# Two more chunks of the up projection in seven block products, their weight sums earlier, and a weight split two units later

**Trace summary.** How to read it: one execution, slowest core, us unless ns; L and a number is a source line. 1 busy time by engine, 2 the same in 40 slices (tenths; PEclk the granted TensorE clock), 3 DMA queues, 4 the chain that set the end, 5 groups by cost and what they waited for, 6 DMA issues and landing times.

```text
span 1518.1 us, 27986 instructions
## 1 busy us (share of the span) xinstructions
PE 1462.5 (96%) x11573; PEld 1285.6 (85%) x11573; DVE 1092.5 (72%) x1556; ACT 732.6 (48%) x1203; POOL 23.3 (2%) x20
## 2 busy tenths in 40 slices
PE   8999999999998999999999899999989999999998
PEld 7988778889998999999777667768667999998876
DVE  5556557885766888888776776686688888885444
ACT  5343443433234446666344455546645555554353
POOL 0000000000000000000000020000000000000000
PEclk9999999999998999999999999999999999999999
DMA  5155124545851234654765122110113233322222
GB/s 187 59 208 205 44 89 140 162 151 180 323 220 57 84 105 141 183 178 138 231 210 173 67 68 94 56 36 29 39 45 112 84 112 112 112 98 84 92 89 84
DMA packets 49230, 185.25 MB, mean 122 GB/s; under 512 B 5456, under 2 KB 5712, under 8 KB 37712
## 3 DMA queue, kind: packets, MB, share of 16 engines
q1 hardware_dynamic: 47952, 181.30, 35.2%
q10 hardware_dynamic: 1152, 2.16, 0.4%
HBM read 167.71 MB, written 15.73 MB: 121 GB/s over the span
## 4 chain that ended last, share of the span: by engine, by line
PE 77%; DVE 12%; ACT 6%; issue 3%; DMA 1%; ACTq 0%; POOL 0%; DVEq 0%; SPq 0%
PE ps L741 15%; PE ps L743 14%; PE ps L742 14%; PE ps L1722 4%; PE ps L1720 4%; PE ps L1721 4%; PE ps L1252 3%; PE ps L1254 3%; PE ps L1253 3%; DVE t L2582 3%; ACT t L1771 2%; PE ps L777 1%; PE ps L778 1%; PE ps L779 1%; PE ps L1426 1%
## 5 line engine op out<-in xcount | busy, mean ns | idle before, releaser
L741 PE MATMUL ps<-t 128*128 128x258 f32 (+3 forms) x1728 | 566.0, 328 | 20.9 <-DVE t L2582 6.5
L743 PE MATMUL ps<-t 128*128 128x258 f32 (+3 forms) x1728 | 554.9, 321 | 0.0
L742 PE MATMUL ps<-t 128*128 128x258 f32 (+3 forms) x1728 | 554.3, 321 | 0.0
L741 PEld LDWEIGHTS ps<-t 128*128 128x128 f32 x1728 | 327.2, 189 | 65.9 <-issue 19.3
L743 PEld LDWEIGHTS ps<-t 128*128 128x128 f32 x1728 | 326.6, 189 | 26.4
L742 PEld LDWEIGHTS ps<-t 128*128 128x128 f32 x1728 | 327.4, 189 | 23.2
L2582 DVE TENSOR_TENSOR t<-t 128x1024 fp32r<-128x1024 f32 (+2 forms) x107 | 175.9, 1643 | 175.0 <-ACT t L1771 174.8
L1771 ACT ACTIVATE t<-t 128x1024 fp32r<-128x1024 f32 (+2 forms) x107 | 148.8, 1391 | 157.6 <-PE ps L743 144.8
L1720 PE MATMUL ps<-t 128*128 128x256 f32 x504 | 140.6, 279 | 0.1
L1722 PE MATMUL ps<-t 128*128 128x256 f32 x504 | 140.5, 279 | 0.0
L1721 PE MATMUL ps<-t 128*128 128x256 f32 x504 | 140.5, 279 | 0.0
(11 more groups left out here) (349 smaller groups left out, 2216.9 us busy)
## 6 DMA issues: line engine op xcount, KB each, us to landing
t<-in_W SPq DMA_DIRECT2D x74, 1024.0 KB, 4.8
t<-in_W SPq DMA_DIRECT2D x74, 512.0 KB, 3.6
t<-in_W SPq DMA_DIRECT2D x115, 256.0 KB, 3.6
up_sums<-t SPq DMA_DIRECT2D x13, 1024.0 KB, 4.8
t<-up_sums SPq DMA_DIRECT2D x28, 256.0 KB, 4.9
t<-up_sums SPq DMA_DIRECT2D x12, 512.0 KB, 5.3
t<-in_W SPq DMA_DIRECT2D x4, 644.0 KB, 3.9
t<-in_XT ACTq DMA_DIRECT2D x8, 264.0 KB, 7.8
```

The source lines that it names most:

```text
L741: pe.matmul(out, wh, xh, start=first, stop=False)
L742: pe.matmul(out, wh, xl, start=False, stop=False)
L743: return pe.matmul(out, wl, xh, start=False, stop=last)
```

**Starting point.**

| what | value |
|---|---|
| median of 3 runs | 1520.8 us (1520.04 to 1522.89) |
| profiled execution | 1519.94 us, span 1518.1 us |
| TensorE (PE) busy | 1462.5 us, 96% |
| VectorE (DVE) busy | 1092.5 us, 72% |
| ScalarE (ACT) busy | 732.6 us, 48% |
| chain that ended last | PE 77%, DVE 12%, ACT 6%, issue 3%, DMA 1% |
| DMA, up_sums<-t | 13 issues of 1024.0 KB |

**Task.**

```python
proj = xn @ w_in[layer]                        # q, k, v of two attentions, f, two gates
o_a = forgetting_attention(...)                # the first attention
o_b = stick_breaking_attention(...)            # the second one
mixed = (sigmoid(g_a) * (o_a @ w_o_fox) + sigmoid(g_b) * (o_b @ w_o_sb)) @ w_out
h = h + rms_norm(mixed, gain1)
u = causal_depthwise_conv(rms_norm(h, gain2) @ w_up, conv_w, conv_b)
u_gate, u_val = jnp.split(u, 2, axis=-1)
ffn = (gelu(u_gate) * u_val) @ w_down
```

**Change tried.** The number of plain chunks falls from nine to seven, and that of chunks in seven products rises from 13 to 15. Two of the weight sums are made while the first attention's values are computed, five in its units, and three of the other eight around the second gates, where it was five; the five others are made in the output projection. The split of the first gate chunk moves from unit 14 of the first attention to unit 16. The making of the block inputs starts two steps earlier, and at the border to the seven products some copies on ScalarE and VectorE change places with the gelu and the gated product.

```diff
...
 PLAIN_BANKS = (1, 2, 5, 6, 0, 3, 5, 6)
 
-PLAIN_UP = 9
+PLAIN_UP = 7
 FAST_UP = 22 - PLAIN_UP
...
         _at += _n
 
-FOX_SUMS = 5
-SUM_UNITS = {2: 0, 3: 1, 5: 2, 6: 3, 8: 4}
+FOX_SUMS = 7
+SUM_UNITS = {2: 2, 3: 3, 5: 4, 6: 5, 8: 6}
 
...
             for n in range(2, AT["ga", 0] + 2):
                 weights(n)
-                if n == 7:
+                if n == 6:
                     sums_load(0)
                     sums_load(1)
-                if n == 9:
+                if n == 7:
                     sums_store(0)
-                if n == 10:
                     sums_store(1)
                     sums_load(2)
                     sums_load(3)
-                if n == 11:
+                if n == 9:
                     sums_store(2)
+                if n == 10:
                     sums_store(3)
                     sums_load(4)
-                if n == 12:
+                    sums_load(5)
+                if n == 11:
                     sums_store(4)
+                    sums_store(5)
+                    sums_load(6)
+                    sums_store(6)
             for n in range(18):
...
                 weights(n)
                 if n == 24:
-                    sums_load(5)
-                    sums_load(6)
-                for i in [n - 21] if 26 <= n < 34 else []:
+                    sums_load(7)
+                    sums_load(8)
+                for i in {26: (7,), 27: (8,), 28: (9,), 31: (10, 11), 32: (12,), 33: (13, 14)}.get(n, ()):
                     sums_store(i)
...
                 name, c, i, parts = FILL_A[f]
                 if part == 0:
-                    if chunk_starts(f):
+                    if chunk_starts(f) and f < 14:
                         split(AT[name, c] + 1)
+                    if f == 16:
+                        split(AT["ga", 0])
                 elif name == "vb":
...
                     up_high(0, 1)
                 first_tap(2 * i)
-                if i == 3:
+                if i == 2:
                     for k in range(5):
                         b_high(k)
-                if i == 4:
+                if i == 3:
                     for k in range(5, 8):
                         b_high(k)
-                if i in (6, 7):
-                    turn_high(i - 6)
+                if i in (5, 6):
+                    turn_high(i - 5)
                 first_tap(2 * i + 1)
+                if i == PLAIN_UP - 1:
+                    up_keep(0, 0)
+                    up_high(0, 2)
                 gelu(i)
-            up_high(0, 2)
             turn_high(2)
...
                     gelu(i - 1)
                     first_tap(2 * i - 1)
-                up_keep(f, 0)
+                    up_keep(f, 0)
                 if more:
...
                     dv.tensor_tensor(ct[32:40, :], cs, ct[0:8, :].bitcast(F), ALU.subtract).then_inc(S["f_d"], 1)
                 evac_v(0, i)
+                if i in (2, 4):
+                    up_sums(i // 2 - 1)
                 if i == 6:
...
                 name, c, i, parts = FILL_A[f]
                 if part == 0:
-                    if chunk_starts(f):
+                    if chunk_starts(f) and f < 14:
                         split(AT[name, c] + 1)
+                    if f == 16:
+                        split(AT["ga", 0])
                 elif name == "vb":
...
                 if f % 2 == 0:
                     split(AT["ga", 0] + f // 2 + 1)
-                    if f >= 22:
-                        up_sums(f // 2 - 6)
+                    if 22 <= f < 28:
+                        up_sums(f // 2 - 4)
                 fill_b(f)
...
             for c in range(4):
                 split(AT["wout", c] + 1)
-                if c < 3:
-                    up_sums(10 + c)
+                if c in (0, 2):
+                    up_sums(10 + 3 * c // 2)
                 for i in range(2):
                     j = 2 * c + i
+                    if i == 1 and c < 3:
+                        up_sums((11, 12, 14)[c])
                     if j % 2 == 0:
...
                 if j >= 2 and part == 0:
                     gated(i - 1)
-                if j == 5:
+                if j == 3:
                     for k in range(5):
                         z_tile(k)
-                if j == 7:
+                if j == 5:
                     for k in range(5, 8):
...
                     for k in range(3):
                         b_low(k)
-                if j == 9:
+                if j == 7:
                     for k in range(3, 8):
                         b_low(k)
-                if j in (11, 13):
-                    turn_sum(j - 11)
-                    turn_sum(j - 10)
-                if j == 15:
+                if j in (9, 11):
+                    turn_sum(j - 9)
+                    turn_sum(j - 8)
+                if j == 12:
                     turn_low(0)
...
                     up_low(f, 3)
                 taps(2 * i - 1)
-                gated(i - 1)
                 if f == 0:
...
                     turn_low(2)
                     up_low(0, 3)
+                gated(i - 1)
+                if f == 0:
                     turn_low(3)
                 if more:
                     up_low(f + 1, 0)
```

**Effect.** The edit hardly moved the run time (+0.29%).

The changed kernel took 1523.6 us (median of 9 runs, 1522.8 to 1527.88), the kernel before 1520.4 us in runs beside it. The ratio is 1.0029, with a 95% interval of 1.0017 to 1.0040: slower by 3.2 us by the medians and 4.4 us by the ratio, where 1512 us was forecast. The profiled execution took 1527.62 us, among the slowest of the nine, with a span of 1525.8 us.

The account below looks back on a forecast made before the run. The prediction took TensorE in the up projection to bound the kernel; its terms, -2.8 -3.5 -3 +0.5 = -8.8 us, gave 1512 us, with 1506 to 1518 eight times in ten.

Parts of the forecast that it names:

- where VectorE has gaps: First attention's values: two weight sums move there into VectorE's gaps, no cost counted, within the -3 us for 405 to 415.
- The split of the first gate chunk two units later: First attention: two units later the chunk has landed, one split remains with about 1 us seen; -3.5 us.
- Fewer sums ahead of the output projection: At 405 to 415, 4.7 us short: the two units ahead of the output projection carry no sums; -3 us.
- a crowd on the DMA engines: At 405 to 415: weights, sum loads and stores crowd the DMA engines, 0.91 busy, where 40 matmuls are short, 4.7 us.
- The sums crowded into the projection itself: Output projection: the rest of the 4.7 us, beyond the -3 us counted, is kept for the sums moved there.
- 24 matmuls fewer: Up projection: two more chunks of seven products, 84 matmuls each in place of 96, save 24 matmuls; -2.8 us.
- a border to the seven products that gains nothing: Border to the seven products: VectorE about 2 us late, second bank copy still late; no net gain, perhaps 1 us lost.
- the way to a slower time: Plain chunks and border: VectorE falls behind, TensorE starves, 10 us; DMA crowd only moves into the output projection; 1524 us.

**Why the prediction was wrong.**

The forecast was 1512 us, 8.8 us faster; the kernel took 1523.6 us, 3 to 4 us slower than before. One step turned the sign.

**The step that failed: two weight sums move to the stretch where the first attention's values are computed, "where VectorE has gaps", at no cost.** The gaps are there, and the sums themselves cost nothing: with the line that issues their loads moved ahead by one weight chunk (46.37 us in place of 74.66 us) and the sums in the same place, the kernel took 1515.29 us, 0.9964 of the kernel before. What cost was a load's place in the DMA queue. The change puts both loads behind the load of weight chunk 6, which waits until the fifth value step has read its buffer. VectorE came to the first sum near 69.5 us, but its load was issued only at 74.66 us and had landed at 81.65. VectorE stood 12.1 us, with the copies that free TensorE's output banks behind that sum. TensorE stood 8.6 us for these copies and came back at a granted clock of 0.50 (1.2 GHz). The first attention began 11.2 us late. This is the main cause: put alone into the kernel before, this part took 1533.27 us, 12 to 13.5 us slower, with the same two waits of 12.1 and 8.5 us. I priced VectorE's time there and did not follow the loads to the wait ahead of them, though the wait stands in the source, and the queue's trace before the change has four weight loads spread from 36.65 to 75.9 us. The Trainium skill (PSUM — Partial Sum Buffer, "Engine vs sequencer instructions") calls VectorE's queue strict FIFO; the trace agrees, as the first bank copy began at 84.44 us, right behind the sum's four operations.

**The split of the first gate chunk two units later, -3.5 us forecast: right in direction, too large.** The wait for that chunk's DMA is gone from the chain, but the first attention became only 1.3 us shorter (127.8 to 126.5). I took all the idle time and the lower clock of 20 us around the split for the split's. In the same work after the change 1.7 of the 2.7 us idle remain and the granted clock is 0.91 as before. The profile names copies of the attention's own softmax for what remains (0.9 us on ScalarE, 0.7 us on VectorE). This part was not run alone.

**Fewer sums ahead of the output projection, -3 us forecast: right in direction, too small, and half of its reason was wrong.** The stretch from the second attention to the second normalisation fell by 5.2 us (104.4 to 99.2). In the 30 us that had lost most, 195 matmuls ended before (45, 73, 77 in 10 us each) and 242 after (78, 79, 85). The forecast named a crowd on the DMA engines, 0.91 busy there. The traces speak against it: after the change 86 matmuls ran in 10 us with the DMA engines at 1.01. They show VectorE instead: in two units its sum of 2.86 us stood between one split and the next, and both sums are gone from there. This part was not run alone either. The sums crowded into the projection itself took nothing back that shows.

**24 matmuls fewer, -2.8 us, and a border to the seven products that gains nothing: the first is right and the second nearly, but a hole was left out of the sum.** The stretch with plain chunks and seven products grew by 1.4 us (251.9 to 253.3). At the border about as much is lost as before, as forecast: the first bank copy on ScalarE is early now, and the second comes late, behind six other operations (VectorE's part was ready 0.5 us before it, so an earlier copy alone would have won little). But in the plain chunks TensorE ran 33 matmuls less in 10 us, 3.9 us, after 2.4 us of waiting for the split of up chunk 4. I had named this only as part of the way to a slower time, and not in the sum. Its cause is the order of the block inputs on VectorE and ScalarE together: with their making moved two steps later on both engines (and the loads early), the hole is gone, the border loses 9 matmuls more, and the stretch is 250.9 us for 253.1. With part of VectorE's work alone moved behind the split, the wait stays, because ScalarE's half of the split is held up too.

**How far the account closes.** With only the loads put right, the stretches up to the end of the first block's seven products differ from those before the change by +0.2, -1.3, -0.1, -5.3 and +1.2 us, together -5.3 us; the timed ratio of 0.9964 says -5.5. That is what the change is worth without the failed step, where -8.8 was forecast. In the changed kernel itself 11.2 - 1.3 - 0.1 - 5.2 + 1.4 = 6.0 us are the change's in the profiled execution, which was among the slowest; the timed runs say 3 to 4. The other 1.7 of the 7.7 us between the two profiled spans lie in the second half of the kernel, which the change does not touch. The kernel before with only the early sums also shows 668.6 us there, and so do all profiled runs of this study (668.6 or 668.7) but that of the kernel before (666.9).

**What to carry to other kernels.**

When work moves earlier on an engine, look where its operands' transfer stands in the queue that issues it, and at every wait ahead of it there: a load is no earlier than the last wait written before it. An in-order engine turns one late operand into a stop of everything behind it, so work that fills a gap may stand before a copy that frees a bank only if its data have landed by then. Before a split that two engines make in turn, look at both programs: taking work away from one of them left the wait where it was. And where a stretch with little TensorE work also has busy DMA engines, look at the chain before blaming the DMA: here it was VectorE.

**What the runs showed of the hardware that was not expected.**

The wait was paid 1.3 times: 8.6 us without a matmul cost 11.2 us, since the granted clock was 0.50 in the 5 us around its end and 0.82 in the next 5. Much shorter waits can cost clock too: after 2.4 us of waiting in the plain chunks the mean granted clock of those 10 us was 0.83, and 3.9 us of matmuls were lost. It is not so each time: with part of VectorE's block inputs moved behind the split, 2.3 us of idle time in the same chunk left the granted clock at 1.00, and 21 matmuls, 2.5 us, were lost.

In the seven products of the second block, at a granted clock of 1.00 throughout, the profile of the kernel before shows 345 matmuls in 40 us and the profile after 342, 0.9% fewer, with the same code. Over those seven products it is 1.6 us (176.4 and 178.0; 178.0 or 178.1 in the four other profiles). Its cause is not known. It is as much as some terms of the forecast, and a reason to subtract stretch by stretch before a difference of spans is put down to a change.
